# High and low parts side by side in wo, q and xo of a hybrid encoder layer

### What does this kernel compute?

```python
def trunk(x, mem, ...):
        h = h + hybrid_mixer(xn, ..., w_o[l])          # ends with merged @ w_o
        hn = rmsnorm(h, norm_xattn_g[l])
        h = h + memory_cross_attention(hn, mem, norm_mem_g[l], w_q[l], w_kv[l], w_xo[l])
        hn = rmsnorm(h, norm_ffn_g[l])
        h = h + swiglu(hn, w_gate_up[l], w_down[l])
...
    q = (hn @ w_q).reshape(bsz, L, XATTN_HEADS, XATTN_HEAD_DIM)
    s = jnp.einsum("blhd,bmhd->bhlm", q, k).astype(jnp.float32) * (XATTN_HEAD_DIM ** -0.5)
    p = jax.nn.softmax(s, axis=-1).astype(v.dtype)
    o = jnp.einsum("bhlm,bmhd->blhd", p, v).reshape(bsz, L, D_MODEL)
    return o @ w_xo
```

### Which lines change?

The stages wo, q and xo take the form that gu and down have: per tile one matmul of 416 columns and one of 208. ScalarE copies the upper half of each result's bank to a buffer (PART), and VectorE adds it: in wo and xo to the residual row, ahead of the addition of the lower half; in q to the lower half, ahead of the product with the norm's factor.

```diff
-PAIRED = ("gu", "down")
+PAIRED = ("wo", "q", "xo", "gu", "down")
...
-            tiles = paired if stage in PAIRED else halves
...
-                last = tiles(bank(r), tile(n, k), x(k), k == 0, k == KT - 1)
+                last = paired(bank(r), tile(n, k), x(k), k == 0, k == KT - 1)
...
-                last = halves(bank(r), tile(n, k), ONP[:, k], k == 0, k == KT - 1)
+                last = paired(bank(r), tile(n, k), ONP[:, k], k == 0, k == KT - 1)
...
-            if 0 <= n - 1 - SLOT0["gu"] < 2 * FT:
-                part_out("gu", n - 1 - SLOT0["gu"])
+            for stage, slots in (("wo", KT), ("q", KT), ("xo", KT), ("gu", 2 * FT)):
+                if 0 <= n - 1 - SLOT0[stage] < slots:
+                    part_out(stage, n - 1 - SLOT0[stage])
...
-            if norm == 2:
-                dve.wait_ge(S("parts"), r - RES0["gu"] + 1)
-                tt(HR[:, k], PART[r % 2][:], HR[:, k], ALU.add)
-            V.tensor_tensor(HR[:, k], src[:, 0:OWN], HR[:, k] if norm else XR[:, k], ALU.add).then_inc(evac, 1)
+            dve.wait_ge(S("parts"), r - RES0["wo"] + 1)
+            tt(HR[:, k], PART[r % 2][:], HR[:, k] if norm else XR[:, k], ALU.add)
+            V.tensor_tensor(HR[:, k], src[:, 0:OWN], HR[:, k], ALU.add).then_inc(evac, 1)
...
-                V.tensor_tensor(Q[:, j], take(RES0["q"] + j)[:, 0:OWN], RB[:, 0:OWN], ALU.mult).then_inc(evac, 1)
+                r = RES0["q"] + j
+                src = take(r)
+                dve.wait_ge(S("parts"), r - RES0["wo"] + 1)
+                dve.wait_ge(evac, r)
+                tt(TOTAL[:], src[:, 0:OWN], PART[r % 2][:], ALU.add)
+                V.tensor_tensor(Q[:, j], TOTAL[:], RB[:, 0:OWN], ALU.mult).then_inc(evac, 1)
```

More of the change, by code:

```diff
@@ L483, in product @@
             return mm(out, w[0], x[0], start=False, stop=last)
-        def halves(out, w, x, first, last):
-            return product(out[:, 0:OWN], w, (x[:, 0], x[:, 1]), first, last)
         def paired(out, w, x, first, last):
@@ L741, in first_results @@
                         pe.wait_ge(S(sem_name), count + k + 1)
-                    tiles(bank(r + i), tile(n + i, k), x(k), k == 0, False)
+                    paired(bank(r + i), tile(n + i, k), x(k), k == 0, False)
             for k in range(early, KT):
@@ L745, in first_results @@
                 for i in range(2):
-                    last = tiles(bank(r + i), tile(n + i, k), x(k), False, k == KT - 1)
+                    last = paired(bank(r + i), tile(n + i, k), x(k), False, k == KT - 1)
                     if k == KT - 1:
@@ L1512, in gate_up @@
             src = take(r)
-            dve.wait_ge(S("parts"), i + 1)
+            dve.wait_ge(S("parts"), r - RES0["wo"] + 1)
             if f >= 2:
```

### Where does the old version spend its time?

One profiled execution on the slowest core, in us unless ns is written; L12 is line 12 of the kernel. 1 busy time (PEld: TensorE's weight loads), 2 busy tenths in 40 slices (PEclk: granted clock), 3 DMA queues, 4 the chain that ended last, 5 costly groups with the idle time before them and its releaser, 6 DMA issues.

```text
span 595.4 us, 9330 instructions; the slowest of 8 cores (583.2 to 595.4 us)
## 1 busy us (share of the span) xinstructions
PE 516.8 (87%) x3492; PEld 479.7 (81%) x3492; DVE 443.8 (75%) x802; ACT 256.9 (43%) x462; POOL 223.3 (38%) x190
## 2 busy tenths in 40 slices
PE   1999699896685889882998999998999999999993
PEld 0884279895674778771998999998999999999993
DVE  0889999996999898983125767664798888886563
ACT  4424820002242432111174656445686666657540
POOL 2000899900977570020015735001634444440111
PEclk9999889999699799996998899999999999999998
DMA  7995613489612135797347556442667677767731
GB/s 168 302 293 207 241 36 92 107 169 220 203 38 71 37 107 157 222 152 164 105 133 221 161 158 206 151 128 72 193 220 241 217 225 221 220 212 215 231 121 57
DMA packets 33884, 99.67 MB, mean 167 GB/s; under 512 B 4912, under 2 KB 11312, under 8 KB 33712
## 3 DMA queue, kind: packets, MB, share of 16 engines
q1 hardware_dynamic: 28048, 92.14, 49.9%
q10 hardware_dynamic: 4752, 3.79, 3.5%
q0 software_dynamic: 1040, 3.15, 2.9%
HBM read 93.40 MB, written 5.67 MB: 166 GB/s over the span
## 4 chain that ended last, share of the span: by engine, by line
PE 56%; DVE 21%; DMA 12%; issue 4%; ACT 4%; POOL 1%; ACTq 1%; SPq 0%; DVEq 0%; POOLq 0%
PE bank L491 18%; PE bank L494 9%; PE bank L527 6%; PE bank L481 5%; PE bank L483 5%; PE bank L482 5%; DMA M<-scratch_L 4%; DMA WR<-W_all 3%; PE bank L549 3%; DMA XS<-xT 2%; DMA scratch_U<-UB 2%; DVE WLO L1167 2%; PE bank L620 1%; DMA scratch_L<-LL 1%; PE bank L777 1%
## 5 line engine op out<-in xcount | busy, mean ns | idle before, releaser
L1167 DVE TENSOR_TENSOR WLO<-WR,WHI 128x1024 fp32r<-128x1024 f32 x102 | 129.1, 1270 | 10.4 <-ACT WHI L881 10.3
L881 ACT ACTIVATE WHI<-WR 128x1024 fp32r<-128x1024 f32 x102 | 106.6, 1051 | 29.1 <-DMA WR<-W_all 12.3
L527 PE MATMUL bank<-XF,WR 128*128 128x208 f32 (+1 forms) x512 | 100.6, 351 | 5.8 <-DVE TG L1453 4.8
L491 PE MATMUL bank<-HNP,WHI 128*128 128x416 f32 x352 | 104.3, 366 | 0.0
L527 PEld LDWEIGHTS bank<-XF,WR 128*128 128x128 f32 x512 | 93.3, 196 | 9.6 <-issue 9.2
L494 PE MATMUL bank<-HNP,WLO 128*128 128x208 f32 x352 | 84.1, 258 | 0.0
L494 PEld LDWEIGHTS bank<-HNP,WLO 128*128 128x128 f32 x352 | 67.0, 190 | 0.0
L452 POOL TENSOR_TENSOR SUMS<-SUMS,SQS 128x208 f32<-128x208 f32 x20 | 28.6, 1429 | 100.8 <-ACT SQS L967 100.8
L491 PEld LDWEIGHTS bank<-HNP,WHI 128*128 128x128 f32 x352 | 63.1, 188 | 0.3
L349 POOL TENSOR_TENSOR AC<-UP,RB 128x208 f32<-128x208 f32 x22 | 33.1, 1503 | 55.9 <-DVE UP L1517 55.9
L491 PE MATMUL bank<-ACTP,WHI 128*128 128x416 f32 x176 | 52.6, 367 | 0.0
(11 more groups left out here) (255 smaller groups left out, 1235.5 us busy)
## 6 DMA issues: line engine op xcount, KB each, us to landing
WR<-W_all SPq DMA_DIRECT2D x150, 512.0 KB, 4.4
XS<-xT SPq DMA_DIRECT2D x8, 513.0 KB, 6.5
scratch_U<-UB ACTq DMA_DIRECT2D x32, 115.0 KB, 5.5
U<-scratch_U SPq DMA_DIRECT2D x4, 920.0 KB, 9.2
M<-scratch_L POOLq DMA_DIRECT2D x8, 256.0 KB, 14.2
MEM<-memT SPq DMA_DIRECT2D x4, 256.0 KB, 5.6
scratch_L<-LL POOLq DMA_DIRECT2D x1, 1024.0 KB, 8.4
XR<-xT SPq DMA_DIRECT2D x1, 832.0 KB, 14.3
```

Of the source, the lines that this page charges most:

```text
L491: return mm(out[:, 0:2 * OWN], w[0], x.rearrange("p h t -> p (h t)"), start=first, stop=last)
L527: last = mm(bank(r)[:, 0:width], WR[n % RAWS][:, c * P:(c + 1) * P], x(k), start=k == 0, stop=k == len(cols) - 1)
L881: return nc.scalar.activation(out, in_, ACT.Copy, scale=scale)
L1167: return V.tensor_tensor(out, full, part.bitcast(F32), ALU.subtract)
```

### What were the times without the change?

| what | value |
|---|---|
| median of 3 runs | 595.57 us (592.78 to 597.83) |
| profiled execution | 597.33 us, span 595.4 us on its slowest core |
| PE busy | 516.8 us, 87% |
| DVE busy | 443.8 us, 75% |
| ACT busy | 256.9 us, 43% |
| wo | 343.2 to 365.3 us from the start of the span |
| q, with attention | 365.3 to 396.5 us |
| xo, with attention | 396.5 to 426.2 us |
| gu and down | from 426.2 us |

### What was predicted before the run?

TensorE was taken to bound wo and q before, VectorE wo and xo after. About 2 us lost, 1.5 won, 3 to 3.5 lost gave about 4 us slower: 599 us, between 593 and 604.

### Faster or slower?

Slower: a run takes 2.6% more time than it did.

The changed kernel took 611.13 us (median of six runs, 608.74 to 614.44), the kernel before 597.52 us beside it: a ratio of 1.0257, 95% interval 1.0206 to 1.0308. The profiled execution took 611.08 us, its span is 609.0 us. It is slower, and by more than was forecast.

The account below looks back on a forecast made before the run.

Parts of the forecast that it names:

- TensorE's bound would turn into VectorE's: In wo and xo, the pace passes from TensorE to VectorE: 2.8 us per slot against 2.7 before.
- gu and down would not change: In gu and down, the time stays as before, adding nothing to the sum.
- about 2 us lost up to q's first results: From wo to the first results of q, longer VectorE rounds less its lead cost about 2 us.
- 1.5 us won in q: In q, TensorE is still the bound and gives back about 1.5 us.
- 3 to 3.5 us lost from xo to the first results of gu: From xo to gu's first results, the last normalized row comes later, costing 3 to 3.5 us.
- the round of 2.8 us: In wo and xo, another addition of about 0.4 us lengthens VectorE's round from 2.39 to about 2.8 us.
- what VectorE's lead would absorb: In wo, the last normalized row comes 3.3 us later plus waits; VectorE's lead leaves about 2 us lost.
- The table load's part: At the ends of wo and xo, waits for ScalarE's copy around its table load, given no size.
- q gives back 1.5 us: In q, TensorE remains the bound, so its saving of about 1.5 us is won.
- The ceiling of the gain: Over the 192 tiles of wo, q and xo, TensorE could give back at most 41 ns each, 7.9 us.

### Why was the prediction wrong?

**The main cause.** In wo and xo VectorE sets the pace, since it makes the low parts of the weights that TensorE waits for (15.4 us of such waits, 1.9 us before), and its steady round per slot grew from 2.39 to 3.23 us: 0.41 us for one addition more, 0.4 us in which that addition waits for GpSimd. ScalarE's copies add waits around its table loads and in the attention. The stretch from the first matmul of wo to the first matmul of down went from 188.7 to 202.0 us. Taken apart by runs, in this order: the paired products alone make it 185.2 us (-3.5); with ScalarE's copies 190.4 us (+5.2); with the additions, ordered so that they do not wait for GpSimd, 198.0 us (+7.6); with the wait 202.0 us (+4.0). The sum is +13.3 us of the 13.6 us between the medians (611.13 and 597.52 us), and the additions with their wait are 11.6 us of it. The split between copies and additions holds for this order: with the additions there, the copies of wo and xo measured 4.5 us.

**What was right.** That TensorE's bound would turn into VectorE's, that the gain on TensorE would then be worth little, and that gu and down would not change (52.6 us of down in both, 99.1 us from the last norm before gu to down in both). The forecast direction was slower, by about 4 us, and it was 13.6.

**The sum, term by term.** Forecast were about 2 us lost up to q's first results, 1.5 us won in q, and 3 to 3.5 us lost from xo to the first results of gu. Measured, with the last step of each norm factor and the attention's end as the borders, were 5.0 us lost (29.6 to 34.6 us after the first matmul of wo), 1.5 us lost (35.6 to 37.1 us) and 6.7 us lost (24.4 to 31.1 us). All three terms failed, the second in its sign too.

**First failed step: the round of 2.8 us.** The addition was priced at 0.4 us, like the one beside it that reads the bank. It took 0.77 or 0.78 us in ten of sixteen rounds. In each of them GpSimd's addition of the squares starts 0.02 us behind the start of VectorE's subtraction of two SBUF operands and lasts 1.68 us; with one column in place of 208 it still lasted 1.24 us, the length of the subtraction and no more, so most of its span is waiting. The new addition, whose operands are both in SBUF and not in a bank, where TensorE's results lie, comes right behind the subtraction and runs until GpSimd has ended and its own work is done. Before, the instruction in that place read one operand from the bank and did not wait: 0.37 us with the same 1.68 us of GpSimd beside it. With the two additions exchanged, or GpSimd cut to one column, the round was 2.84 us and the stretch 4.0 and 5.1 us shorter. Where GpSimd starts first, VectorE is the one that waits: in the first such round of wo GpSimd's addition lasts 0.62 us, and the subtraction behind it 1.66 us in place of 1.22 us (before it was the same, 0.63 and 1.67 us).

```profile
354.80 0.62 POOL L452 TENSOR_TENSOR SUMS<-SUMS,SQS 128x208 f32<-128x208 f32 x1 [8.21 <-ACT SQS L962]
354.84 1.66 DVE L1163 TENSOR_TENSOR WLO<-WR,WHI 128x1024 fp32r<-128x1024 f32 x1
```

The Trainium skill, page "SBUF — State Buffer", section "Who interferes with whom", says that a VectorE instruction with two SBUF inputs contends with a GpSimd instruction that reads SBUF; the same page of the Trainium skill, section "Summary: rules for kernel authors", says that the second of the two to issue blocks until the first has finished. The trace agrees in both directions: 1.24 us for one column behind the subtraction, 0.78 against 0.37 us for the addition behind GpSimd.

**Second failed step: what VectorE's lead would absorb.** I let the last row of wo come 3.3 us later, plus some wait, and took 2 us of it as lost at q's first results. It came 6.2 us later. There was no lead to speak of: before, from the second row of wo on, no addition to the residual row waited for TensorE. VectorE stood idle for 1.34 us ahead of the norm in q, waiting for the sum of squares; that was all the slack there was.

```profile
371.79 0.38 DVE L1157 TENSOR_TENSOR NT<-RB 128x208 f32<-128x208 f32 x1 [1.34 <-ACT RB L900]
```

The last step of the norm factor of q began 34.6 us instead of 29.6 us after the first matmul of wo, 5.0 us later. In xo the same happened without slack: from the attention's end to the last row 25.8 us in place of 18.7 us, where I had 3 to 3.5 us for the loss. The table load's part was named as "waits" but not priced: VectorE waits 1.46 us for the copy in wo and as much in xo, since the copy stands behind the load and behind the copy of a whole slot. In each about 0.7 us of it stood there before, as a longer wait for ScalarE's high part (1.24 and 1.23 us in place of 0.54 us), so that about 0.8 us each is new. In xo VectorE waits another 1.08 us ahead of the second row, where the copy stands behind that of a whole slot; 0.3 us of this stood there before.

**Third failed step: q gives back 1.5 us.** TensorE was busy for 30.97 of 31.20 us in q before, and I took that as its bound. The saving exists: with the paired products and neither copies nor additions, q with its attention took 33.9 us in place of 35.6 us. But the copies and additions of q were priced at nothing, and with them it took 37.1 us. With the change made in q alone the stretch to down grew, 189.9 us against 188.7 us. What ends last there is then the attention's round trip, scores, softmax and the next row of q, through VectorE and ScalarE in their program order; the copy (0.34 us behind a 1.05 us copy of weights) and the addition (0.38 us) stand in it, and TensorE waits 2.9 us for rows of q, which it did not before.

**The ceiling of the gain** was put at 7.9 us by tile, as an upper bound. Even with no copy and no addition only 3.5 us came, 1.7 of it in q; in wo VectorE's round of 2.40 us per slot was there already, and wo's last row came only 0.5 us earlier.

### What carries over to other kernels?

Before moving work from TensorE to VectorE, set VectorE's round per slot beside the one that TensorE will have: here both were 2.39 us, TensorE's an estimate from its 299 ns per tile in gu, so whatever was added to VectorE's came on top. Write that round down operation by operation, with what stands beside it on the other engines. gu has the paired form in both kernels and TensorE is busy there for 73.00 of 73.00 us; what the form is worth in gu was not tried. Where GpSimd works beside VectorE, look which instruction follows its start: one with an operand in the bank passed by, one with both in SBUF waited, and exchanging two lines was worth 4.0 us here. Copies on an engine that was more than half idle (43% busy) still cost about 5 us, mostly where their place in that engine's order was behind a table load or the copy of a whole slot.

### What else the runs showed

TensorE's clock fell on some cores where it had stood waiting, and not on others with the same wait. With the copies but without the additions two cores of one profile differ behind wo's table load, about 12 to 15 us after the first matmul of wo (busy time by stretch, the granted clock is the third number from the end):

```profile
351.00:354.00 3.00, 3.00 (x13) 2.92 (x12) 2.09 (x4) 2.49 (x7) 1.69 (x1) 0.50 0.55 187
```

```profile
357.00:360.00 3.00, 2.47 (x16) 2.46 (x17) 2.46 (x5) 1.91 (x4) 1.32 (x1) 1.00 0.31 68
```

The first had 0.50, the 1.2 GHz level, after 3 us in which TensorE was busy for 1.30; the second kept 1.00, the 2.4 GHz level, after 3 us with 1.28 at the same place, and its stretch to down was 190.4 us against 191.3 us. The changed kernel shows such a fall too, 0.57 from 423 to 427 us, behind 3 us with TensorE busy for 0.30. All eight of its cores have it, six at 0.50 for 3.4 us and two for 6.8 us, and their stretches are the same, 201.9 to 202.0 us on the six and 202.0 us on the two. With wo and xo adding from the bank two undisturbed cores have such a fall and four have none, and the stretch is 193.6 us on the two and 193.5 or 193.6 us on the four. Three cores of the changed kernel fell once more, 13 us after the first matmul of wo, and have 202.0 us like the others. In both kernels these numbers show no cost of a fall; the 0.9 us stand only in the run with the copies and without the additions.
